# A hybrid decoder layer on eight cores: gate sums of two blocks ahead, constants behind the first pair, and 7 of 31 taps on VectorE from token tile 2 on

**Trace summary.** The page is one execution under the profiler, slowest core; times in us unless marked ns, Lnnn a source line. Parts: engine busy times, 40 slices in busy tenths (PEclk is TensorE's granted clock), DMA queues, the critical chain, the costliest instruction groups (busy, mean ns, idle before and its releaser), DMA issues.

```text
span 2164.0 us, 33663 instructions; the slowest of 8 cores (2153.7 to 2164.0 us)
## 1 busy us (share of the span) xinstructions
PE 2105.9 (97%) x11370; PEld 980.7 (45%) x11570; DVE 1068.0 (49%) x1453; ACT 909.2 (42%) x1442; POOL 638.0 (29%) x532
## 2 busy tenths in 40 slices
PE   7999999999999999999999999999999999999997
PEld 3444444444444444444444444444444444444456
DVE  2212363813365234813677456854686367743604
ACT  1111232563346533473346433563347234651473
POOL 1000040604433333604450433313450445040232
PEclk9999999999999999999999999999999999999999
DMA  9998769999889999877657565664757465535466
GB/s 142 133 139 174 191 160 215 243 173 182 233 228 204 188 221 249 203 188 228 220 173 217 164 201 195 185 191 152 253 167 205 156 215 180 178 137 195 144 218 204
DMA packets 119208, 413.39 MB, mean 191 GB/s; under 512 B 15104, under 2 KB 62464, under 8 KB 79360
## 3 DMA queue, kind: packets, MB, share of 16 engines
q1 hardware_dynamic: 96336, 314.69, 47.3%
q0 software_dynamic: 12336, 77.67, 23.4%
q10 hardware_dynamic: 10368, 18.88, 2.4%
HBM read 447.88 MB, written 58.79 MB: 234 GB/s over the span
## 4 chain that ended last, share of the span: by engine, by line
PE 85%; DMA 5%; DVE 4%; issue 2%; ACT 2%; POOL 1%; ACTq 0%; DVEq 0%; POOLq 0%; SPq 0%
PE ps L572 80%; PE ps L626 4%; DVE sgt L1061 2%; DMA wsl<-wblk 1%; DMA wsl<-wbf 1%; DMA apre<-xblk 1%; POOL u L1267 1%; POOL u L1264 1%; DMA xbf<-xblk 1%; ACT tA L885 0%; DMA h<-wblk 0%; PE ps L636 0%; DVE cvb L1048 0%; DVE sgt L1057 0%; DVE cvh L1051 0%
## 5 line engine op out<-in xcount | busy, mean ns | idle before, releaser
L572 PE MATMUL ps<-xbf,wsl 128*128 128x512 bf16 x2565 | 577.6, 379 | 10.1 <-DVE apre L1069 3.2
L572 PE MATMUL ps<-bx,wsl 128*128 128x512 bf16 x2508 | 561.7, 379 | 6.2 <-issue 2.4
L572 PE MATMUL ps<-h,wsl 128*128 128x512 bf16 (+1 forms) x2709 | 543.2, 360 | 7.3 <-DMA wsl<-wblk 4.1
L572 PEld LDWEIGHTS ps<-xbf,wsl 128*128 128x128 bf16 x2624 | 254.0, 98 | 314.5 <-issue 13.4
L572 PEld LDWEIGHTS ps<-h,wsl 128*128 128x128 bf16 x2752 | 269.5, 98 | 277.1 <-issue 8.2
L572 PEld LDWEIGHTS ps<-bx,wsl 128*128 128x128 bf16 x2560 | 249.2, 98 | 306.8 <-issue 8.9
L572 PE MATMUL ps<-xbf,h 128*128 128x512 bf16 x1001 | 224.6, 384 | 16.9 <-DMA h<-wblk 15.0
L1264 POOL TENSOR_TENSOR u<-u,mu 128x512 f32<-128x512 f32 x64 | 91.3, 1427 | 423.6 <-ACT mu L800 423.5
L1013 DVE SCALAR_TENSOR_TENSOR u<-un,cwn_s,u 128x512 f32<-128x512 bf16 x224 | 192.6, 860 | 29.9 <-ACT u L783 9.2
L885 ACT ACTIVATE tA<-ps 128x512 f32<-128x512 f32 x256 | 151.5, 592 | 104.1 <-PE ps L572 78.4
L1078 DVE TENSOR_TENSOR tA<-ps,tA 128x512 f32<-128x512 f32 x128 | 87.0, 689 | 207.8 <-PE ps L572 189.1
(11 more groups left out here) (101 smaller groups left out, 1654.0 us busy)
## 6 DMA issues: line engine op xcount, KB each, us to landing
wsl<-wbf SPq DMA_DIRECT2D x225, 1024.0 KB, 5.9
wsl<-wblk POOLq DMA_DIRECT2D x39, 1024.0 KB, 18.1
rep<-u0d SPq DMA_DIRECT2D x256, 135.0 KB, 5.0
wbf<-wsl SPq DMA_DIRECT2D x15, 1024.0 KB, 18.1
yblk<-res ACTq DMA_DIRECT2D x56, 256.0 KB, 3.6
xbf<-xblk POOLq DMA_DIRECT2D x12, 1024.0 KB, 15.0
wbf<-wblk POOLq DMA_DIRECT2D x9, 1024.0 KB, 34.0
xft<-xblk SPq DMA_DIRECT2D x32, 256.0 KB, 8.2
```

Of the source, the lines that this page charges most:

```text
L572: m = e.matmul(out, lhsT=l, rhs=r, start=start and k == 0, stop=stop and k == len(pairs) - 1)
```

**Old kernel.**

- time, median of 3 runs: 2167.28 us (2167.1 to 2169.1)
- profiled execution, its own time: 2165.51 us
- its span (slowest core; all cores): 2164.0 us (2153.7 to 2164.0)
- TensorE (PE) busy: 2105.9 us, 97%
- VectorE (DVE) busy: 1068.0 us, 49%
- ScalarE (ACT) busy: 909.2 us, 42%
- GpSimd (POOL) busy: 638.0 us, 29%
- device memory read, written: 447.88 MB, 58.79 MB
- chain that ended last: PE 85%, DMA 5%, DVE 4%, issue 2%, ACT 2%, POOL 1%

**Task.**

```python
b_a, c_a, v_a, val_b, gate_b, g_a, g_b = jnp.split(x @ w_in, 7, axis=-1)
y_a = (b_a * causal_depthwise_conv(c_a * v_a, conv_a_w)) @ w_out_a       # 3 taps
u = val_b * sigmoid(gate_b)                                              # GLU
u = causal_depthwise_conv(u, conv_b_w) + conv_b_bias                     # 31 taps
y_b = silu(layernorm(u, ln_b_gamma, ln_b_beta)) @ w_out_b
mix = (sigmoid(g_a) * y_a + sigmoid(g_b) * y_b) @ w_o
x = layernorm(alpha * x + mix, ln1_gamma, ln1_beta)
x = layernorm(alpha * x + square(relu(x @ w_up)) @ w_down, ln2_gamma, ln2_beta)
```

**Patch.** Three things are changed together. `HY` goes from 4 to 2: tiles 2 and 3 also take six steps on TensorE and seven taps on VectorE, in the order of steps that tiles 4 to 7 had. In the first and the last pass the gate sums of blocks 0 and 1 (and their sigmoids) come before the `y` sums of block 0. The loads of the constants (128, 16, 28, 28 and 12 KB) leave the start of the sync queue and follow the first pair, and VectorE's ten operations that prepare them are spread over the pairs of the GLU's third to fifth tile.

```diff
-HY = 4
+HY = 2
@@ walk
     for k, m in GLU_PAIRS:
         do("glu_pair", k, m)
+        if (k, m) == (0, 0):
+            do("constants_load")
+        if k in (2, 3, 4):
+            do("constants", 4 * (k - 2) + m)
...
         for j in range(8):
-            mixer_weights(i, j)
+            if i in (0, LAST) and j < 2:
+                if j == 0:
+                    for k in range(2):
+                        mixer_weights(i, k)
+                        do("s3_gates", i, k)
+            else:
+                mixer_weights(i, j)
+                do("s3_gates", i, j)
             do("s3", i, j)
@@ tensor_program
-            def s3(i, j):
+            s3_slot = {}
+
+            def s3_gates(i, j):
                 n, x, s = 8 * i + j, xbf[i % 2], slot[0]
+                s3_slot[j] = s
                 w.wait_ge(xb_in[i % 2], xb_value(i))
                 for half in range(2):
                     b = bank("g", 2 * n + half)
                     sums(b[:, :], [(wk(s, kc, 2 * half), x[:, kc, :]) for kc in range(8)]).then_inc(g_mm, 1)
+
+            def s3(i, j):
+                n, s = 8 * i + j, s3_slot[j]
                 w.wait_ge(s1a_dve, 7 * (8 * i + 8))
@@ vector_program
-            def prologue():
-                w.wait_ge(cwb_in, 16)
-                e.tensor_scalar(out=cwb, in0=cwb, scalar1=0.5, scalar2=None, op0=ALU.mult).then_inc(consts, 1)
...
-                for j in range(8):
-                    e.tensor_tensor(out=cwrep[:, j, :, :],
...
+            def constants(n):
+                if n == 0:
+                    w.wait_ge(cwb_in, 16)
+                    e.tensor_scalar(out=cwb, in0=cwb, scalar1=0.5, scalar2=None, op0=ALU.mult).then_inc(consts, 1)
+                elif n < 9:
...
+                    e.tensor_tensor(out=cwrep[:, n - 1, :, :],
...
+                elif n == 9:
...
@@ sync_program
-            def prologue():
+            def constants_load():
                 e.dma_start(out=ident4, in_=ident4_d).then_inc(id_in, 16)
                 e.dma_start(out=cwb, in_=cwb_d).then_inc(cwb_in, 16)
```

More of the change, by code:

```diff
@@ L734, in tensor_program @@
                       lnc_stats=lnc_stats, ln1_stats=ln1_stats, ln2_stats=ln2_stats, half_stats=half_stats,
-                      s1a=s1a, s3=s3, mix_begin=mix_begin, mix=mix, up_begin=up_begin, up=up,
+                      s1a=s1a, s3_gates=s3_gates, s3=s3, mix_begin=mix_begin, mix=mix, up_begin=up_begin, up=up,
                       down=down, down_half=down_half))
@@ L928, in scalar_program @@
                       lnc_stats=lnc_stats, ln1_stats=ln1_stats, ln2_stats=ln2_stats, lnc_out=lnc_out,
-                      ln1_out=ln1_out, ln2_out=ln2_out, s1a=s1a, s3=s3, x_again=x_again, mix=mix, up=up,
+                      ln1_out=ln1_out, ln2_out=ln2_out, s1a=s1a, s3_gates=s3_gates, x_again=x_again, mix=mix, up=up,
                       down=down, down_half=down_half, half_stats=half_stats, half_out=half_out, end=end))
@@ L951, in add @@
                 return e.tensor_tensor(out=out, in0=a, in1=b, op=ALU.add)
-            def prologue():
-                w.wait_ge(cwb_in, 16)
-                e.tensor_scalar(out=cwb, in0=cwb, scalar1=0.5, scalar2=None, op0=ALU.mult).then_inc(consts, 1)
-                w.wait_ge(id_in, 16)
-                w.wait_ge(consts, 1)
-                for j in range(8):
-                    e.tensor_tensor(out=cwrep[:, j, :, :],
+            def constants(n):
[3 more added lines that the diff above has]
+                elif n < 9:
+                    w.wait_ge(id_in, 16)
+                    w.wait_ge(consts, 1)
+                    e.tensor_tensor(out=cwrep[:, n - 1, :, :],
                                     in0=xft[0][:, None, 0:32].to_broadcast([128, 4 * KS, 32]),
-                                    in1=cwb[:, j, :, None].to_broadcast([128, 4 * KS, 32]),
+                                    in1=cwb[:, n - 1, :, None].to_broadcast([128, 4 * KS, 32]),
                                     op=ALU.mult).then_inc(consts, 1)
-                w.wait_ge(vectors_in, 48)
-                e.tensor_scalar(out=cwn[:], in0=cwn[:], scalar1=0.5, scalar2=None, op0=ALU.mult).then_inc(consts, 1)
+                elif n == 9:
+                    w.wait_ge(vectors_in, 48)
+                    e.tensor_scalar(out=cwn[:], in0=cwn[:], scalar1=0.5, scalar2=None,
+                                    op0=ALU.mult).then_inc(consts, 1)
             def glu(k, j):
@@ L1198, in half_scale @@
                                 op=ALU.mult).then_inc(half_tail, 1)
-            walk(dict(prologue=prologue, glu_pair=glu_pair, glu_halo=glu_halo, conv_sums=conv_sums,
+            walk(dict(constants=constants, glu_pair=glu_pair, glu_halo=glu_halo, conv_sums=conv_sums,
                       late_taps=late_taps, lnc_stats=lnc_stats, ln1_stats=ln1_stats, ln2_stats=ln2_stats, s1a=s1a,
@@ L1407, in half_out @@
                 e.dma_start(out=yblk[LAST, :, e_, c], in_=u[:, e_, c]).then_inc(y_out[e_], 16)
-            walk(dict(prologue=prologue, glu_pair=glu_pair, glu_halo=glu_halo, spread=spread,
+            walk(dict(constants_load=constants_load, glu_pair=glu_pair, glu_halo=glu_halo, spread=spread,
                       late_taps_load=late_taps_load, x_again=x_again, weights_ahead=weights_ahead, use_weights=use_weights,
```

**Predicted.** TensorE was taken to bound the kernel where the change acts: 2167.3 - 7.0 (convolution) - 4.2 (gate sums) - 1.5 (constants) + 2.5 (weight waits) = 2157.1 us; predicted 2157 us, range 2151 to 2163.

**After the run.** Run time stayed within half a per cent, up by 0.23%.

The kernel became slower: a median of 2173.56 us (20 runs) against 2167.74 us of the kernel before (20 runs beside them), ratio 1.0023, 95% interval 1.0015 to 1.0031. The forecast was 2157 us. The ratios leave out slow executions, in which one die ran at a lower granted clock (7 of the 20 of the changed kernel and 3 of the other 20, without which the medians are 2172.51 and 2167.49 us), and for the last two experiments, where one die did so throughout, only cores 4 to 7 are used. The experiments ran on other chips, with the kernel before beside them, so ratios are compared.

A forecast was written before the change was run, and what follows sets the result against it.

The forecast's parts named there:

- the gate sums of two blocks: First and last pass: block 1's 16 gate-sum products outlast TensorE's waits for apre and bx, so 4.2 us go.
- constants behind the first pair: Kernel start: moving about 212 KB of constants out of TensorE's 15.0 us wait for first blocks gives back roughly 1.5 us.
- a pair of convolutions: Tiles 2 and 3, four pairs each: 3.57 to 2.70 us a pair, so TensorE loses 7.0 us, all on the chain.
- VectorE would have room for the taps: Passes of tiles 2 and 3: seven taps for 16 blocks hide, as later passes leave VectorE at 147 of 235 us.
- a third of the saving, 2.5 us, turns into weight waits: Passes 1 and 2: with DMA at 0.94, added loads and weights asked for 3.5 us sooner cost 2.5 us.
- the new loads: Late taps' loads in passes 1 and 2: eight of 133 KB per pass, 5 us of transfer at 210 GB/s.
- its strongest way to the other side: Transfers pace both passes: convolution saves nothing, 2.1 MB of loads add 10 us, 2171.6 us; chance of slower 0.06.

The follow-up runs named there:

- the last two experiments: Against the kernel before: whole change with tiles 2 and 3's window loads left out and convolutions at old places, 0.9960; whole change with those loads into unread buffers, 1.0007.

**Why the prediction was wrong.**

The main cause of the measured outcome: with seven taps on VectorE for tile 2, 1.6 MB more transfers fall into the one phase in which the transfers already had no room, the `up` phase at 680 to 750 us. There the weights come late, and TensorE's transfer waits between 560 and 800 us rise from 2.3 to 10.0 us in the mean of the cores, to 15.6 us on core 5. The pass that convolves tile 2 became 7.2 us longer (241.5 to 248.7 us, mean of the cores), while the one that convolves tile 3 became 3.2 us shorter (238.2 to 235.0). About half of the waits comes from new loads (each block's window for the taps, 130 KB), half from loads that moved (six of a tile's eight convolutions now stand in the `up` phase, two before, with the spread copies they call for, four loads of 135 KB for each block). With the window loads left out the ratio was 0.9995 in place of 1.0023; with the convolutions of tiles 2 and 3 at their old places it was 0.9989; with both it was 0.9960 (cores 4 to 7 alone, like their kernel before), and there the waits were 0.1 us.

Point by point:

- That the gate sums of two blocks would cover the first pass's wait (2.4 us) and the last pass's (1.8 us), and that constants behind the first pair would give back 1.5 us, was right: the change without its convolution part had a ratio of 0.9972, 6 us gained where 5.7 were forecast. In its trace both waits are gone, and TensorE's transfer waits in the first 300 us are 14.0 us, mean of the cores, for 16.1 before.
- That a pair of convolutions would fall from 3.57 to 2.70 us on TensorE, and VectorE would have room for the taps, was right: the trace shows 2.70 us, and on the slowest core TensorE waited 1.0 us for VectorE between 560 and 800 us. The pass of tile 3 gave 3.2 us of the forecast 3.5. In the pass of tile 2 the saving came out only with both causes removed: there the two passes together took 6.4 us less than without the convolution part (one trace each), of the forecast 7.0.
- The step that failed is the price put on the transfers: "a third of the saving, 2.5 us, turns into weight waits". TensorE's waits for transfers between 560 and 800 us rose by 7.7 us in the mean of the cores (by 9.3 us over the trace of the change without its convolution part). Over the whole kernel the convolution part cost 11 us (ratio 0.9972 without it, 1.0023 with it) where it was to save 4.5; if the 7.0 us of TensorE's work are taken as saved, the transfers and what follows from them took some 18 us from the slowest core, an estimate. The prediction counted the new loads, 5 us of transfer a pass, and then charged less than they take. It did not count the spread copies at all, since their number stays the same; but their places change. At a steady 200 GB/s, 1.6 MB take 8 us (an estimate), close to the 7.7 us found.
- It also took one pass for two. It put the DMA engines at a share of 0.94 and the 4.1 us of weight waits down to the passes of tiles 2 and 3 alike. Timed pass by pass, the same core of the kernel before shows 0.95 and 0.82, and all 4.1 us lie in the first of the two; in the second, at 800 to 1050 us, no core waited for a transfer. The pass without room could be told from the trace of the kernel before.
- The prediction named as its strongest way to the other side that transfers set the pace of both passes, 2171.6 us. That is what came, in one pass of the two. In the other, at 800 to 1050 us, seven of eight cores wait for no transfer after the change. That the time of this rival lies near the measured one is in part luck: it has 5 us more in each pass and no saving, where the one pass lost more and the other gained. With the change from tile 3 on the ratio was 0.9976, no worse and no better than without it (0.9972), though the pass of tile 3 was 3.3 us shorter; the pass before it took 2.0 us more in one trace each, and why is open.
- Two things made the waits dearer than their length. The granted clock was lower after them: on core 1 it averaged 0.994 in place of 0.998, about 9 us (0.004 of 2172, an estimate) of the 18.3 us that this core lost. With 16.9 us more of TensorE's waits of all kinds and 7 us less of convolution the sum is 18.9. Of its waits 8.5 us fall between 300 and 560 us, ahead of tile 2's convolution. There the waits for transfers rose from 0.7 to 3.0 us in the mean of the cores; as the variants with the same steps up to there had 0.6 to 1.5 us, this rise is not shown to come from the change. The second thing is that the time is that of the slowest core: with the window loads left out, the mean core was 5 us faster than before and the slowest core 1 us.

Passes of tiles 2 and 3 in the kernel before, core 6 (stretch, length, busy PE, PEld, DVE, ACT, POOL, granted clock, DMA share, GB/s):

```profile
555.00:798.00 243.00, 236.36 (x1261) 106.52 (x1280) 103.92 (x135) 109.81 (x169) 89.51 (x83) 0.99 0.95 210
799.00:1036.00 237.00, 234.66 (x1261) 106.23 (x1281) 101.94 (x135) 109.61 (x169) 83.18 (x71) 1.00 0.82 217
```

The clock on core 1 of the changed kernel around the 3.4 us wait that ended at 716 us (same columns):

```profile
710.00:715.00 5.00, 2.91 (x31) 1.03 (x29) 4.48 (x8) 3.42 (x6) 0.00 (x0) 1.00 1.00 211
715.00:720.00 5.00, 3.69 (x29) 1.37 (x30) 1.59 (x3) 0.69 (x1) 0.00 (x0) 0.71 1.05 329
720.00:725.00 5.00, 5.00 (x24) 2.19 (x23) 4.18 (x6) 2.64 (x5) 0.53 (x1) 0.94 1.03 247
725.00:730.00 5.00, 5.00 (x25) 2.29 (x24) 1.45 (x3) 3.91 (x8) 0.53 (x1) 1.00 0.92 182
```

In the ten microseconds from 715 on the mean granted clock is 0.71 and 0.94, so part of it was at the lower level, 1.2 GHz, after TensorE had stood still: up to 1.75 us of full-speed time are gone (0.29 and 0.06 of 5 us) beside the wait itself.

**What to carry to other kernels.**

A change that takes work off the busiest engine is to be priced by phase, with the transfers that it adds and those that it only moves: where the DMA engines are already full and the engine already waits for its weights, bytes divided by the rate that the phase shows is a better first estimate of the wait than a share of it (here 8 us, with 7.7 found). A wait total is to be split by pass before it is put down to one. Where a kernel has one phase of casts and stores, an order of steps that is free in the quiet passes can be tried from the next pass on, or with its loads kept out of that phase. With eight cores, look at the waits of every core, not at the mean: the slowest sets the time.

**What the runs showed of the hardware.**

The landing time of a small load depends on what is under way. The 130 KB window loads (one for each block of tile 2), after the change on core 1, 560 to 800 us:

```profile
DMA to landing us min/median/max: 11.4/20.4/27.6
```

and before the change, on the same core in a quiet pass, 1235 to 1470 us:

```profile
DMA to landing us min/median/max: 4.9/6.1/6.9
```

In the changed kernel's next pass, 800 to 1050 us, the median on core 1 was 9.0 us. A load runs about two blocks ahead of its taps, and in `up` a block comes with every 40 products, about 9 us (the timeline of core 1 has 80 of them in 17.44 us), so 20.4 us are longer than the 18 us of its lead, an estimate. So VectorE waits for them, and the sync queue, which holds each new load back until an older block's taps are done, waits for VectorE; core 1, waits of VectorE, 560 to 800 us:

```profile
DVE u L1033 <- DMA un<-u0d: 11.6, 2, 8.3
```

and of the sync queue:

```profile
SPq L93 <- DVE u L1033: 6.3, 2, 3.7
```

The small loads go out on the sync queue and the fp32 weights on GpSimd's, and yet the one delays the other. The Trainium skill, page "DMA: Bandwidth & Descriptors", section "Issuing engines are not separate DMA queues", says that transfers issued from different engines run on the same 16 engines and interleave; the trace agrees, with nine weight loads falling to six at nearly the same 200 GB/s.

Neighbouring cores do not fare alike. In the profiled execution of the changed kernel one core of each pair (0 and 1, 2 and 3, and so on) was slow: 2159.0 and 2172.0, 2153.7 and 2166.3, 2154.0 and 2165.7, 2169.9 and 2151.1 us. Over the 13 executions that the ratio counts, the two cores of a pair lie 13.6 us apart in the mean, against 4.0 us in the change without its convolution part and in the kernel before beside it. Which of the two is slower changes from one execution to the next (core 0 in 3 of the 13, core 1 in 10), so it is no fixed property of a core. The Trainium skill, page "HBM Reference", section "Specifications (TRN2)", says that the two cores of a domain share its bandwidth; a split of that bandwidth that favours one of the two would look like this, but no run here measured it.
